# A reordered opening: one ordered queue of casting loads, bias products later, and new instruction orders in a two-role hybrid layer kernel

## The diff under test

Eight things are different. The first loads stand ahead of the branch on the role, in one order, with the first x pair ahead of w_ada blocks 2 and 3. The casting queue is let go when two blocks of w_ada have been used, not four. It now also carries the second x pair (into buffers not used yet), W_s and g_v, and on the head core its order is wv, x, wg half, g_v, wu half, W_s, wg half, wu half, wx. W_s and g_v are cast on the way in, so the staging tile wsst and its copies go. The loads of the rows no longer wait for the modulation. On the head core a new order `OPEN` puts the first group's `v`, `g` and `u` ahead of and between the `ws` steps, with the first of the second group; `add` leaves out steps already placed. On the tail core the odd x/B/C blocks of one group, not of two, use the second PSUM tile. The other orders of both roles are permuted as well; `ALONE` is shown as one example, and `LAST`, `HALF0`, `HALF1`, `FIN`, `SAM`, `START`, `BESIDE` and `MID` are changed in the same manner.

```diff
--- before.py
+++ after.py
...
+ORDERS["head"]["OPEN"] = """
+v.0.0 v.0.1 u.0.0 rv.M.1 vs.0.0 sq.M.1 vn.0.0 g.0.0 ge.0.0 vs.0.1 g.0.1 u.0.1 ge.0.1 tr.M.1.0 ue.0.0 ws.0.0 ev.M.1.0
+xs.M.1 ge.0.2 tr.M.1.1 g.0.2 ev.M.1.1 g.0.3 ws.1.0 vn.0.1 ws.0.1 ue.0.1 ws.0.2 ws.0.3 u.0.2 ue.0.2 ws.1.1 ge.0.3
+ws.1.2 g.1.0 vs.1.0 ue.0.3 vn.1.0 me.0.0 v.1.0 u.0.3 mx.0.0 ge.1.0
+""".split()
...
-    plan = []
+    plan, placed = [], set()
     with_dt = {k: k - LAG for k in range(LAG, 0)}
 
-        if ok:
+        if ok and step not in placed:
+            placed.add(step)
             plan.append(step)
...
-        for k in range(2):
-            for w in range(4):
-                add(k or sm, "ws", k, w)
+        for token in orders["OPEN"]:
+            kind, rest = entry(token)
+            add(True, kind, *rest)
         for m in range(nm - 1):
...
-        wsst = sb("wsst", [128, 8, 128], F32, late)
-        wsst2 = [wsst, gate5[:].rearrange("p (g m) -> p g m", g=8)]
+        x_of_2 = [b_[1][:].rearrange("p k m -> p (k m)").bitcast(F32) for b_ in (hM, bufC)]
...
-                    at = "O" if p[1] < min(nf, 2) and p[2] % 2 else "X"
+                    at = "O" if p[1] < min(nf, 1) and p[2] % 2 else "X"
...
-                e.dma_start(out=scT[:], in_=cT).then_inc(d_cT, 16)
-                for blk in range(2):
-                    e.dma_start(out=ada[blk][:].rearrange("p k m -> p (k m)"), in_=w_ada[blk]).then_inc(d_ada[blk], 16)
-                e.dma_start(out=smallc[:, 0:124], in_=small_d).then_inc(d_const, 16)
...
-                load_x(*loads[0])
-                e.dma_start(out=cmF[:], in_=cmask_d.rearrange("c p m -> p c m")).then_inc(d_cm, 16)
-                for blk in range(2, 8):
-                    if blk >= 4:
-                        e.wait_ge(ada_mm, blk - 3)
+                for blk in range(4, 8):
+                    e.wait_ge(ada_mm, blk - 3)
                     e.dma_start(out=ada[blk % 4][:].rearrange("p k m -> p (k m)"), in_=w_ada[blk]).then_inc(d_ada[blk % 4], 16)
-
-                    if blk == 7:
-                        load_x(*loads[1])
-                        e.wait_ge(mod_ready, 1)
-                        e.dma_start(out=rowsA[0:NV, :], in_=bada_g).then_inc(d_rows, 16)
-                        e.dma_start(out=rowsB[0:NV, :, :], in_=gpost5.rearrange("j (g m) -> j g m", m=128)).then_inc(d_rows, 16)
-                        e.dma_start(out=rowsB[33:34, :, :], in_=bs_d[sm]).then_inc(d_rows, 16)
-                        e.dma_start(out=rowsA[32:34, :], in_=brow_d).then_inc(d_rows, 16)
-                        if sm:
-                            e.dma_start(out=wsst2[0][:], in_=wsT_d[1]).then_inc(d_ws, 16)
-                        e.dma_start(out=wsst2[1], in_=wsT_d[0]).then_inc(d_ws, 16)
-                        if not sm:
-                            e.dma_start(out=wsst[:].rearrange("p g m -> p (g m)"), in_=gvB_d).then_inc(d_gv, 16)
+                e.dma_start(out=rowsA[0:NV, :], in_=bada_g).then_inc(d_rows, 16)
+                e.dma_start(out=rowsB[0:NV, :, :], in_=gpost5.rearrange("j (g m) -> j g m", m=128)).then_inc(d_rows, 16)
+                e.dma_start(out=rowsB[33:34, :, :], in_=bs_d[sm]).then_inc(d_rows, 16)
+                e.dma_start(out=rowsA[32:34, :], in_=brow_d).then_inc(d_rows, 16)
+                load_x(*loads[2])
...
-                def load_x_proj():
-                    load_block(wx, 0, B_X, d_wx[0])
+                def load_weights():
+
+                    e.wait_ge(ada_mm, 2)
                     if nf:
-                        e.wait_ge(ada_mm, 6)
-                    load_block(wx, 1, B_X + 1, d_wx[1])
-                    load_block(wx, 2, B_X + 2, d_wx[2])
-
-                def load_weights():
-
-                    e.wait_ge(ada_mm, 4)
-                    if nf:
-                        load_x_proj()
-                    for w_, blk, d_ in ((wg, B_G, d_wg), (wv, B_V, d_wv), (wu, B_U, d_wu)):
-                        for hf in range(2):
-                            load_block(w_, hf, blk + hf, d_[hf])
+                        load_block(wx, 0, B_X, d_wx[0])
+                        load_x_ahead()
+                        load_block(wx, 1, B_X + 1, d_wx[1])
+                        load_block(wx, 2, B_X + 2, d_wx[2])
+                        load_ws()
+                        load_block(wv, 0, B_V, d_wv[0])
+                        load_block(wv, 1, B_V + 1, d_wv[1])
+                        load_gv()
+                        load_block(wg, 0, B_G, d_wg[0])
+                        load_block(wu, 0, B_U, d_wu[0])
+                    else:
+                        load_block(wv, 0, B_V, d_wv[0])
+                        load_block(wv, 1, B_V + 1, d_wv[1])
+                        load_x_ahead()
+                        load_block(wg, 0, B_G, d_wg[0])
+                        load_gv()
+                        load_block(wu, 0, B_U, d_wu[0])
+                        load_ws()
+                    load_block(wg, 1, B_G + 1, d_wg[1])
+                    load_block(wu, 1, B_U + 1, d_wu[1])
                     if not nf:
-                        load_x_proj()
+                        for hf in range(3):
+                            load_block(wx, hf, B_X + hf, d_wx[hf])
+
+                def load_x_ahead():
+                    S, s = pairs[1]
+                    for j in range(2):
+                        row = s * 256 + j * 128
+                        e.dma_start(out=x_of_2[j], in_=xq[row:row + 128, :]).then_inc(d_x2, 16)
+
+                def load_ws():
+                    if sm:
+                        e.dma_start(out=WsT_s, in_=wsT_d[1]).then_inc(d_ws, 16)
+                    e.dma_start(out=WsT[:], in_=wsT_d[0]).then_inc(d_ws, 16)
+
+                def load_gv():
+                    e.dma_start(out=gvB[:], in_=gvB_d).then_inc(d_gv, 16)
...
-                        e.tensor_tensor(out=(WsT[:] if step[1] else WsT_s), in0=wsst2[step[1]][:], in1=cmF[:, 1 + 2 * v, :][:, None, :].to_broadcast([128, 8, 128]),
+                        e.tensor_tensor(out=(WsT[:] if step[1] else WsT_s), in0=(WsT[:] if step[1] else WsT_s), in1=cmF[:, 1 + 2 * v, :][:, None, :].to_broadcast([128, 8, 128]),
                                         op=ALU.mult).then_inc(ws_masked, 1)
-                    elif kind == "ws" and step == ("ws", 1, 3):
-                        e.wait_ge(d_gv, 16)
-                        e.tensor_copy(out=gvB[:], in_=wsst[:].rearrange("p g m -> p (g m)")).then_inc(gv_ready, 1)
...
+        def first_loads(e):
+
+            e.dma_start(out=scT[:], in_=cT).then_inc(d_cT, 16)
+            e.dma_start(out=ada[0][:].rearrange("p k m -> p (k m)"), in_=w_ada[0]).then_inc(d_ada[0], 16)
+            e.dma_start(out=smallc[:, 0:124], in_=small_d).then_inc(d_const, 16)
+            e.dma_start(out=ada[1][:].rearrange("p k m -> p (k m)"), in_=w_ada[1]).then_inc(d_ada[1], 16)
+            for j in range(2):
+                e.dma_start(out=xin[j][:], in_=xq[128 * j:128 * j + 128, :]).then_inc(d_x[j], 16)
+            e.dma_start(out=cmF[:], in_=cmask_d.rearrange("c p m -> p c m")).then_inc(d_cm, 16)
+            for blk in (2, 3):
+                e.dma_start(out=ada[blk][:].rearrange("p k m -> p (k m)"), in_=w_ada[blk]).then_inc(d_ada[blk], 16)
+
         def by_core(which):
 
             def program(e):
+                if which == 4:
+                    first_loads(e)
...
 ORDERS["head"]["ALONE"] = """
-sq.M.1 rv.M.1 xb.0.0 g.0.0 v.0.0 ge.0.0 u.0.0 mx.-1.1 xa.0.0 tp.0.0 xs.M.1 xb.0.1 g.0.1 sl.0.0 xa.0.1 vs.0.0 ue.0.0
-vn.0.0 u.0.1 ge.0.1 tp.0.1 xb.0.4 sl.0.1 me.-1.1 xa.0.4 ue.0.1 tr.M.1.0 ev.M.1.0 tr.M.1.1 tp.0.4 sl.0.4 v.0.1 ev.M.1.1
-dt.0 dq.0 xb.0.5 xa.0.5 tp.0.5 vs.0.1 g.0.2 u.0.2 dp.0 ge.0.2 ue.0.2 xb.0.2 xa.0.2 hl vn.0.1 sl.0.5 g.0.3 mx.0.0 u.0.3
-tp.0.2 ge.0.3 ue.0.3 me.0.0 cu.0 ce.0 xb.0.3 xa.0.3 tp.0.3 sl.0.2 wl gt.0 sl.0.3
+sq.M.1 xb.0.0 xa.0.0 g.0.0 v.0.0 ge.0.0 rv.M.1 u.0.0 sl.0.0 xb.0.1 xs.M.1 tp.0.0 vs.0.0 g.0.1 xa.0.1 ue.0.0 u.0.1
+ge.0.1 tp.0.1 vn.0.0 mx.-1.1 xa.0.4 xb.0.4 me.-1.1 tr.M.1.0 sl.0.1 ue.0.1 ev.M.1.0 ev.M.1.1 tr.M.1.1 tp.0.4 dq.0 v.0.1
+mx.0.0 tp.0.5 vs.0.1 xa.0.5 dt.0 dp.0 sl.0.4 ue.0.2 hl xb.0.5 g.0.2 xb.0.2 xa.0.2 ge.0.2 u.0.2 ge.0.3 tp.0.2 vn.0.1
+ue.0.3 g.0.3 wl sl.0.5 u.0.3 xb.0.3 xa.0.3 cu.0 sl.0.2 sl.0.3 tp.0.3 me.0.0 gt.0 ce.0
 """.split()
 
 ORDERS["head"]["LAST"] = """
```

More of the change, by code:

```diff
@@ L36 @@
 ORDERS["tail"]["START"] = """
[L37 to L41, removed]
@@ L42 @@
-tr.M.0.0 ev.M.0.0 tr.M.0.1 ev.M.0.1
+sq.F.1 tp.0.0 xa.0.0 rv.F.1 xa.0.1 xs.F.1 xb.0.0 xb.0.1 dq.0 dp.0 sl.0.0 dt.0 xb.0.2 xa.0.2 ce.0 tp.0.1 ev.F.1.0 cu.0
+ev.F.1.1 tr.F.1.0 sq.M.0 tp.0.2 sl.0.1 rv.M.0 xa.0.3 tr.F.1.1 xb.0.3 sl.0.2 ev.M.0.0 tp.0.3 xa.0.4 xb.0.4 tr.M.0.0
+sl.0.3 xa.1.0 tr.M.0.1 sl.0.4 tp.0.4 xd.0.0 tf.0.0 xs.M.0 xb.1.0 ev.M.0.1 hd.0 ws.1.0 xd.0.1 tp.1.0 tf.0.1 ws.1.1 bt.0
+tb.0 ws.1.2 ms.0 hc.1 rv.F.2 sq.F.2 sl.1.0 v.0.0 vs.0.0 vn.0.0 hu.0 xb.1.1 dt.1 dq.1 xa.1.1 v.0.1 tp.1.1 xb.1.2 dp.1
@@ L43 @@
```

(70 more changed lines are left out.)

30 lines of the change are left out of this document (14 added, 16 removed).

## The program it belongs to

```python
mod = jax.nn.silu(c) @ w_ada + b_ada
shift, scale, gate = jnp.split(mod, 3, axis=-1)
h = rms_norm(x, g_pre) * (1 + scale[:, None]) + shift[:, None]
proj = h @ w_in
z, xbc, dt_raw, u, v, gt = jnp.split(proj, [i1, i2, i3, i4, i5], axis=-1)
xbc, conv_new = causal_conv(xbc, conv_prev, conv_w, conv_b)
...
y, ssm_new = ssd_scan(xs, dt, a, ...)
ssd_out = (y + d_skip[:, None] * xs).reshape(bsz, L, SSD_WIDTH) * jax.nn.silu(z)
v_n = layer_norm(v, g_v, beta_v)
gmlp_out = jax.nn.silu(gt) * u * gmlp_spatial(v_n, w_s, b_s)   # w_s is masked lower-triangular
mix = jnp.concatenate([ssd_out, gmlp_out], axis=-1) @ w_out
out = x + gate[:, None] * rms_norm(mix, g_post)
```

## Where the time went without the edit

| what | before |
|---|---|
| median of 3 runs | 1450.27 us (1449.97 to 1451.05) |
| the profiled execution, its own time | 1453.04 us |
| its span, core 2, the slowest (head) | 1451.4 us |
| spans of the other head cores (0, 4, 6) | 1449.1, 1449.9, 1449.1 us |
| spans of the tail cores (1, 3, 5, 7) | 1398.3, 1400.8, 1404.2, 1398.5 us |
| core 2: TensorE busy over the span | 1344.7 us (93%) |
| core 2, 0 to 50 us: TensorE busy, granted clock, DMA share | 35.78 us, 0.93, 0.93 |
| core 2, 50 to 100 us: the same | 9.55 us, 0.50, 0.98 |
| core 2, 100 to 150 us: the same | 50.00 us, 0.92, 0.48 |
| core 2, 600 to 700 us and 700 to 900 us: TensorE busy | 87.22 us, 186.79 us |
| core 2, 900 to 1300 us: TensorE busy | 399.79 us |

### Its profile

One profiled execution on the slowest core, in us unless ns is written; L12 is line 12 of the kernel. 1 busy time (PEld: TensorE's weight loads), 2 busy tenths in 40 slices (PEclk: granted clock), 3 DMA queues, 4 the chain that ended last, 5 costly groups with the idle time before them and its releaser, 6 DMA issues.

```text
span 1451.4 us, 31349 instructions; the slowest of 8 cores (1398.3 to 1451.4 us)
## 1 busy us (share of the span) xinstructions
PE 1344.7 (93%) x10988; PEld 939.7 (65%) x10988; DVE 815.2 (56%) x1596; ACT 785.9 (54%) x1269; POOL 725.5 (50%) x525
## 2 busy tenths in 40 slices
...
GB/s 291 199 143 216 48 117 144 162 102 133 59 117 59 106 115 59 44 138 73 62 103 182 138 88 72 62 88 88 74 88 69 79 80 54 88 89 86 62 60 75
DMA packets 58645, 149.15 MB, mean 103 GB/s; under 512 B 4721, under 2 KB 27276, under 8 KB 55732
## 3 DMA queue, kind: packets, MB, share of 16 engines
...
## 4 chain that ended last, share of the span: by engine, by line
PE 90%; DMA 4%; DVE 2%; ACT 1%; issue 1%; POOL 1%; SPq 0%; DVEq 0%; ACTq 0%; POOLq 0%
PE psG L1036 20%; PE psO L1282 18%; PE psX L1078 14%; PE psO L1103 9%; PE psX L1036 8%; PE psG L1247 2%; PE psQ L1257 2%; PE psQ L1266 2%; DMA gate<-wsT 2%; DMA ada<-w_ada 1%; PE psQ L1187 1%; PE psQ L1212 1%; PE psQ L1207 1%; PE psQ L1259 1%; PE psG L1155 1%
## 5 line engine op out<-in xcount | busy, mean ns | idle before, releaser
L1627 DVE SCALAR_TENSOR_TENSOR acc<-psX,smallc,acc 128x256 f32<-128x256 f32 x684 | 286.0, 478 | 111.6 <-ACT acc L1391 111.3
L968 POOL TENSOR_TENSOR EW<-EW,mCBT 128x1024 bf16<-128x1024 bf16 x76 | 160.6, 2126 | 140.6 <-ACT EW L1524 140.6
L1078 PE MATMUL psX<-hT,wx 128*128 128x259 bf16 (+1 forms) x1824 | 224.9, 276 | 5.9 <-DVE acc L1627 5.9
L1078 PEld LDWEIGHTS psX<-hT,wx 128*128 128x128 bf16 x1824 | 175.2, 98 | 44.8 <-issue 7.3
L1391 ACT ACTIVATE acc<-psX,smallc 128x256 f32<-128x256 f32 x228 | 124.9, 562 | 99.6 <-PE psX L1078 99.4
L957 POOL TENSOR_TENSOR M<-DA,cmF 128x1024 bf16<-128x1024 f32 x76 | 142.7, 1902 | 16.3 <-DMA gc_scr<-bufC 15.5
L1036 PE MATMUL psG<-hT,wz 128*128 128x256 bf16 x1216 | 150.5, 282 | 0.0
L1282 PE MATMUL psO<-wout,bufB 128*128 128x512 bf16 x608 | 143.5, 379 | 0.0
L1282 PE MATMUL psO<-wout,gC 128*128 128x512 bf16 x608 | 140.4, 379 | 2.9 <-DVE tmpo L1841 2.9
L1103 PE MATMUL psO<-wv,hM 128*128 128x512 bf16 x608 | 138.0, 380 | 0.0
L1036 PEld LDWEIGHTS psG<-hT,wz 128*128 128x128 bf16 x1216 | 120.8, 101 | 23.1 <-issue 4.3
...
## 6 DMA issues: line engine op xcount, KB each, us to landing
...
ada<-w_ada SPq DMA_DIRECT2D x8, 1024.0 KB, 9.9
```

What stands on the lines that cost most here:

```text
L968: e.tensor_tensor(out=EW[:, hh * 8:(hh + 1) * 8, :], in0=EW[:, hh * 8:(hh + 1) * 8, :], in1=mCBT[:, hh:hh + 1, :].to_broadcast([128, 8, 12 ...
L1078: r = e.matmul(dst, lhsT=wx[:, t // 2, kc, (2 * (t % 2) + c) * 128:(2 * (t % 2) + c + 1) * 128], rhs=hT[g % 2][:, kc, 4:260] if g == nf + ...
L1627: op = e.scalar_tensor_tensor(out=dst, in0=src, scalar=cw[:, i, k:k + 1], in1=dst, op0=ALU.mult, op1=ALU.add)
```

## A guess before measuring

The prediction took the head cores' opening as bound by loads and clock, with TensorE-bound work behind it. The opening's 32 us gain, with 2 us up or down for the permuted orders, gave 1418 us, range 1402 to 1436.

## Measured

Run time went down by 1.6%.

The kernel after took 1428.2 us (median of 4 runs) against 1450.12 us for the kernel before, measured beside it (median of 4). The ratio of the two is 0.9844, with a 95% interval of 0.9824 to 0.9863: faster by 22.6 us, or 1.6%. One run of the four (1526.11 us) was disturbed; it counts in the median but not in the ratio, so the gain by the ratio is a little more than the 21.9 us between the two medians.

What follows compares the result with a forecast made beforehand.

Steps and rivals of the forecast that it cites:

- a gain of 32 us: Opening on the head core: to end at 102 us instead of 134, a gain of 32 us that reaches the end.
- the head cores set the time, and the tails do not cap the gain: Whole kernel: core 2 spans 1451.4 us, the slowest tail core 1404.2; tails at 1404 or less do not cap the gain.
- the bias products, which the gMLP mixing adds, held back the first products: Opening: two transfers for bias products, 24.34 and 12.41 us, precede the first g product at 103.18 us.
- to start 8 us earlier: Casting loads in the opening: start some 8 us earlier, yet with DMA saturated the last wu half still lands near 78.
- to come at 57 us: Modulation in the opening: about 5 us later than 52, as it shares bandwidth sooner.
- The opening was to be done at 102 us instead of 134: End of the first v of group 1: 102 us instead of 134, a gain of 32 us.
- as dense as the old one: Opening from 57 us: some 36 us of TensorE work at full clock, bias products included, held only by the loads.
- a value between the levels: Clock in the opening: end near 93 us at full clock, near 129 at half; 102 taken between them.
- the permuted orders bring little, 2 us up or down: Permuted orders: little gain in the steady part; of 26 us idle around 600 to 900 us, 2 counted up or down.
- TensorE 99.9% busy: Steady part: TensorE is 99.9% busy, so the permuted orders there can bring little.

## Afterwards

### Why the forecast's range held, for reasons mostly wrong

The main cause of the gain is not the opening that the change is named for, but the reordered steps of the head cores far behind it. With the orders of the last group of part 1 and of part 2 changed alone, and the old opening, the kernel took 1434.38 us (ratio 0.9879), a gain of 17.6 us. With the new opening and the old late orders it took 1450.42 us (ratio 0.9983), a gain of 2.5 us. Both changes together, the kernel after, gain 22.6 us. The forecast was 1418 us, with a gain of 32 us that was to come from the opening alone.

**Right: the head cores set the time, and the tails do not cap the gain.** The head cores span 1422 to 1425 us after, the tail cores 1374 to 1380.

**Right: the bias products, which the gMLP mixing adds, held back the first products.** Put back in front of the first v in the kernel after, they cost 11.3 us (ratio 0.9922 against 0.9844); the first v moved from 65.1 to 97.4 us.

**Wrong in size: a gain of 32 us from the opening.** On core 2 the kernel after was ahead by 6.4 us at the first v product of the third group and by 8.6 us through the rest of part 1. Three parts of that sum were off:

- The casts (the loads of w_in that turn float32 into bfloat16) were to start 8 us earlier and the modulation (shift and scale, which every first product needs) to come at 57 us. The casts were issued at 22.5 us instead of 24.8. They stand behind GpSimd's own work on the first x pair, and that came at 20.8 us instead of 15.4, because the constants cmF took 14.9 us to land instead of 8.6. The modulation came at 61.2 us (before: 51.5), as w_ada blocks took 18.8 us to land instead of 9.9. With the casts let go by four used blocks of w_ada again, and so issued at 33.7 us, these blocks took 12.9 us, the modulation came at 53.2 us and the first v of the third group 3.8 us earlier. So 8.0 of the 9.7 us by which the modulation came later are the early casts. The slow first loads are there with the late casts too: core 2 moved 298 GB/s from 8 to 16 us where it moved 411 before. The tail cores now load at that time as well; no run shows how much of it is theirs. The Trainium skill ("DMA: Bandwidth & Descriptors", section "Queues, rings and completion order") says that each DMA engine takes turns between the queue rows, a packet at a time; the traces agree in direction, since plain blocks landed in 18.8 us with the early casts and in 12.9 with the later ones, while the DMA share stands at 1.0.
- The opening was to be done at 102 us instead of 134. The first v began at 65.1 us and that of the second group, the point meant, ended only at 116.7. From the first product to the first v of the third group the kernel before took 66.2 us (from 103.2) and the kernel after 97.9 (from 65.1). Of the 31.7 us more, 8.0 are the bias products, now among this work. Another 14.8 are waits of TensorE (4.42 for ACT between the first two v, 1.68, 1.35 and 2.84 around the bias products, 4.49 for DVE's dt). The other 8.9 us are left for matmuls at the lower clock. So 38.0 us of earlier start less 31.7 leave 6.4 (rounded).
- The new order was taken to be as dense as the old one. It is not: with the bias products in front and no transfer to wait for, the new order took 81.3 us for the work that the old one did in 66.2, with 9.4 us of waits that the old one doesn't have. Two v products now stand side by side and share one PSUM tile (4.4 us), and the dt products follow each other with nothing between (4.5 us). The work that was moved into idle time thus needs more time than it did in its old place.

The clock is part of this. In the kernel before, the granted clock was 0.50 (1.2 GHz) from 50 to 100 us, while TensorE was busy for 9.55 us, and 1.00 (2.4 GHz) from 900 to 1300 us, while it was busy for 399.79. In the kernel after it was 0.84 from 50 to 100 us and 0.83 from 100 to 150. The forecast took a value between the levels, which is what came; it left out that the waits of the moved work would pull the clock down again (0.54 from 124 to 131 us, behind the 4.49 us wait for dt). The Trainium skill ("TensorE: Matmul & The Clock Gate", section "Part 1: The HAM clock gate") has it that the throttled state is the default and that activity releases it; the trace agrees by these values.

**Wrong: the permuted orders bring little, 2 us up or down.** The forecast had read 26 us of idle time of TensorE between 600 and 900 us and had not asked what TensorE waited for. In the kernel after 14.6 us of it are left. On core 2, 11.2 us of TensorE waiting for DVE's update of the samples' state became 3.9, and 5.9 us of waiting for the convolution at the end of part 1 became 0.8. Idle time was not all of it either: matmuls behind a long wait ran at the lower clock, as the sixteen z products that took 3.59 us behind the waits for the samples' state where they take 1.92. Undoing the sample orders alone cost 8.1 us, undoing the order of the last group alone 11.7 us. The steady half-steps of part 2, also permuted, gave nothing: the lead is 26.9 us at output step 8 and 27.1 at step 34. There the forecast held, with TensorE 99.9% busy.

**Where the parts don't add up.** The opening alone (2.5 us) and the late orders alone (17.6) make 20.1, and together 22.6. The intervals of these gains are wider than the gap (the opening alone 0.9 to 3.9 us, the late orders alone 15.1 to 20.2), so the times do not show it; the traces do. The opening's lead of 8.6 us on core 2 is real, but the old order of the last group, behind the new order of the groups ahead of it, gave 4.9 us of it back by the start of part 2, and on core 6, then the slowest, 4.8 of 5.5 us. The two errors of the forecast had opposite signs, 32 us instead of at most 9 for the opening and about 0 instead of 18 for the late orders, and that is why 1428.2 lies in its range, which is luck.
